# A ring of four U tiles in place of six in a decoder layer with expert retrieval

**Profiler page.** The page is one execution under the profiler, slowest core; times in us unless marked ns, Lnnn a source line. Parts: engine busy times, 40 slices in busy tenths (PEclk is TensorE's granted clock), DMA queues, the critical chain, the costliest instruction groups (busy, mean ns, idle before and its releaser), DMA issues.

```text
span 3084.9 us, 28074 instructions
## 1 busy us (share of the span) xinstructions
PE 1806.1 (59%) x9033; PEld 903.3 (29%) x9033; DVE 1953.8 (63%) x5181; ACT 407.5 (13%) x1087; POOL 1973.1 (64%) x2119
## 2 busy tenths in 40 slices
PE   6974666674566767556667654455555555454335
PEld 3742333342233334223334321122222222121001
DVE  1257666656666665576665566677777777777442
ACT  1022101011210101120110111001101111110001
POOL 0035666666666666676666667777677777776775
PEclk9986878886788788777888775666767766666567
DMA  9768999999999999999999999999999999999998
GB/s 336 255 237 331 406 406 406 407 406 410 408 404 398 407 407 395 413 405 407 407 403 404 404 410 402 400 402 414 386 402 399 413 403 402 407 395 372 413 413 345
DMA packets 372130, 1206.14 MB, mean 391 GB/s; under 512 B 38393, under 2 KB 86817, under 8 KB 371986
## 3 DMA queue, kind: packets, MB, share of 16 engines
q0 software_dynamic: 298336, 1083.65, 88.4%
q1 hardware_dynamic: 68610, 117.82, 10.6%
q10 hardware_dynamic: 5040, 2.90, 0.4%
HBM read 1195.46 MB, written 8.76 MB: 390 GB/s over the span
## 4 chain that ended last, share of the span: by engine, by line
DMA 34%; DVE 23%; POOL 17%; issue 9%; PE 9%; ACT 1%; POOLq 0%; ACTq 0%; DVEq 0%
DMA wide<-in_expert_u_dram,u_idx 14%; DMA v_all<-in_expert_v_dram,v_idx 14%; POOL v_all L1263 8%; DMA u_rows<-in_expert_u_dram,u_idx 7%; POOL wide L1251 6%; PE ps_y L2013 5%; DVE wide L1717 4%; POOL u_rows L1251 3%; DVE u_rows L1717 2%; PE ps_a L1955 2%; DVE pick L1670 2%; DVE pick L1676 1%; DVE pick_f L1681 1%; DVE top_i L1635 1%; DVE top_i L1642 1%
## 5 line engine op out<-in xcount | busy, mean ns | idle before, releaser
L2013 PE MATMUL ps_y<-v_all,spread 128*32 128x512 f32 x4032 | 827.4, 964 | 1083.0 <-DMA v_all<-in_expert_v_dram,v_idx 1071.5
L1263 POOL DMA_INDIRECT v_all<-in_expert_v_dram,v_idx x1008 | 953.6, 946 | 448.4 <-issue 276.0
L1717 DVE CUSTOM_DVE_ANT_0 wide<-wide,ps_x 128x1024 f32<-128x1024 f32 x684 | 823.2, 1219 | 591.7 <-DMA wide<-in_expert_u_dram,u_idx 557.9
L1251 POOL DMA_INDIRECT wide<-in_expert_u_dram,u_idx x684 | 647.4, 946 | 312.1 <-issue 169.1
L2013 PEld LDWEIGHTS ps_y<-v_all,spread 128*32 128x32 f32 x4032 | 162.8, 149 | 1523.0 <-issue 1502.9
L1717 DVE CUSTOM_DVE_ANT_0 u_rows<-u_rows,ps_x 128x1024 f32<-128x1024 f32 x340 | 410.7, 1219 | 267.6 <-DMA u_rows<-in_expert_u_dram,u_idx 253.3
L1251 POOL DMA_INDIRECT u_rows<-in_expert_u_dram,u_idx x340 | 321.4, 945 | 153.2 <-issue 83.6
L1955 PE MATMUL ps_a<-wide,h2T 128*128 128x256 f32 x1024 | 266.4, 418 | 9.9 <-ACT h2T L1369 5.4
L1955 PEld LDWEIGHTS ps_a<-wide,h2T 128*128 128x128 f32 x1024 | 210.2, 211 | 116.4 <-issue 75.8
L1825 PE MATMUL ps_m<-hT,w_ring 128*128 128x256 f32 x768 | 186.3, 397 | 0.0
L1825 PEld LDWEIGHTS ps_m<-hT,w_ring 128*128 128x128 f32 x768 | 149.9, 201 | 48.2 <-issue 28.7
(11 more groups left out here) (322 smaller groups left out, 1838.3 us busy)
## 6 DMA issues: line engine op xcount, KB each, us to landing
w_ring<-in_w_in_dram SPq DMA_DIRECT2D x60, 512.0 KB, 10.5
v_all<-in_w_ada_dram SPq DMA_DIRECT2D x24, 1024.0 KB, 8.1
v_all<-in_expert_v_dram,v_idx POOLq DMA_INDIRECT x1008, 8.9
w_ring<-in_w_out_dram SPq DMA_DIRECT2D x24, 512.0 KB, 10.7
wide<-in_expert_u_dram,u_idx POOLq DMA_INDIRECT x684, 8.9
wide<-in_w_in_dram SPq DMA_DIRECT2D x5, 2048.0 KB, 21.4
out_rows<-in_x_prompt_dram SPq DMA_DIRECT2D x13, 512.0 KB, 7.0
wide<-in_w_q_dram SPq DMA_DIRECT2D x1, 6144.0 KB, 24.3
```

The source lines that it names most:

```text
L1251: pool.indirect_dma_start(u_rows[g % URING][:, :], None, t["expert_u"][0], bass.IndirectOffsetOnAxis(ap=idx, axis=0)).then_inc(u_landed[g ...
L1263: pool.indirect_dma_start(home[:, :], None, t["expert_v"][0], bass.IndirectOffsetOnAxis(ap=idx, axis=0)).then_inc(landed, 16)
L1717: dve.tensor_tensor_reduce(rows[:, :], rows[:, :], x, 1.0, 0.0, ALU.mult, ALU.add, acc).then_inc(done, 1)
L2013: last = pe.matmul(ps_y[32 * j:32 * j + 32, c * HALF:(c + 1) * HALF], spread[n % 2][:, 32 * m:32 * m + 32], homes[j][0][:, c * HALF:(c + 1 ...
```

**Timings so far.**

| | us |
|---|---|
| median of 3 runs | 3088.81 (3087.04 to 3089.14) |
| the profiled execution's own time | 3086.82 |
| its span in the trace | 3084.9 |
| GpSimd busy | 1973.1 (64%) |
| VectorE busy | 1953.8 (63%) |
| TensorE matmul busy | 1806.1 (59%) |
| mean DMA traffic | 391 GB/s over the span |

**Reference program.**

```python
s = jnp.einsum('thpc,hpkc->thpk', q, sub_keys)
sv, si = lax.top_k(s, PEER_TOPK)
cand = sv[:, :, 0, :, None] + sv[:, :, 1, None, :]
cv, ci = lax.top_k(cand.reshape(tb, PEER_HEADS, PEER_TOPK * PEER_TOPK), PEER_TOPK)
...
expert = (i1 * N_KEYS + i2).reshape(tb, PEER_HEADS * PEER_TOPK)
g = jax.nn.softmax(cv, axis=-1).reshape(tb, PEER_HEADS * PEER_TOPK)
act = jax.nn.gelu(jnp.einsum('tkd,td->tk', expert_u[expert], xb), approximate=False)
return jnp.einsum('tk,tkd->td', g * act, expert_v[expert])
```

**Patch.** The U ring gets four places, all in `wide`. The two tiles that it gives up are replaced by two tiles of the same size, `more_rows`, that only the last V tiles use, so `tail_rows` keeps eight places: two in `yT`, two in `more_rows`, four of the U ring. The waits follow `URING`: a U gather now waits for the dot four tiles back.

```diff
-    URING = 6
+    URING = 4
...
-        u_rows = spare + [sb(f"u_rows{s}", [P, D]) for s in range(len(spare), URING)]
+        u_rows = spare[:URING]
+        more_rows = [sb(f"more_rows{s}", [P, D]) for s in range(2)]
...
-        tail_rows = [yT_flat[:, 0:D], yT_flat[:, D:2 * D]] + u_rows
+        tail_rows = [yT_flat[:, 0:D], yT_flat[:, D:2 * D]] + more_rows + u_rows
...
-            return tail_rows[m], tail_landed[m], (before if m >= 2 else 0) + j // (2 * RING) + 1
+            return tail_rows[m], tail_landed[m], (before if m >= RING - URING else 0) + j // (2 * RING) + 1
...
-        tail_landed = [sem(f"tail_landed{s}") for s in range(2)] + u_landed
+        tail_landed = [sem(f"tail_landed{s}") for s in range(RING - URING)] + u_landed
```

**After the run.** Change in run time: +8.5%.

With four U tiles the kernel takes 3346.98 us (median; 3346.17 to 3351.73) against 3088.97 us: 258 us more, a ratio of 1.0846 (95% interval 1.0833 to 1.086). The forecast was 3170 us.

A forecast was written before the change was run, and what follows sets the result against it. GpSimd issuing gathers and the DMA engines carrying them were taken to bound the kernel at nearly the same pace. 3089 plus 54 (late searches) plus 28 (earlier ones) gave 3171; predicted 3170 us, between 3112 and 3240.

The forecast's parts named there:

- the path and the sign: At head searches, GpSimd with four tiles stops two pairs, 5.0 us, earlier, V gathers stop too; slower, chance 0.89.
- Both reliefs: Faster landing returns 3.2 us a search in rounds 20 to 29; GpSimd's 11.7 us a round of slack helps earlier rounds.
- landing falls to about 6 us, which returns 3.2: U tiles after a search's hold land in about 6 us, not 9.2, leaving 1.8 us a search, 54 us for thirty.
- the slack of the earlier rounds: Before round 20, GpSimd has 91.1 - 79.4 = 11.7 us a round spare; forty searches cost 0.7 us each, 28 us.
- the tail: At the kernel's end, the two added tiles only keep its eight places; nothing counted.
- the strongest objection: At searches, landing falls by the whole 5.0 us to 4.2, DMA stays full, time stays 3089 us; within 0.2%: chance 0.08.

**Why the prediction was right in its path and wrong in its size.**

**The cause.** The kernel went from 3089 to 3347 us, 258 us slower (forecast: 3170, at most 3240), because VectorE's head searches, about 8 us each in one piece, free no U tile, and four tiles let GpSimd issue two pairs of gathers less than six before it must wait for a dot. V gathers wait behind the blocked U gather, and the DMA queue runs dry: in rounds of three searches the traffic from 2 to 4 us behind a search's end fell from 351 GB/s on average to 74, in rounds of two from 406 to 169. With the ring left at four and each search cut into four parts between dots, the kernel took 3121 us, 226 less; the same cut with six tiles gave 15 us (3072). So six and four tiles differed by 49 us in place of 258, and some 209 us hang on the length of that hold, and not on where the tiles lie or on a steady loop that is too short. Rounds without a search lost only 0.7 us each.

**Right: the path and the sign.** The forecast said that GpSimd would stop two pairs, 2 x 2.48 = 5.0 us, earlier at each search, with the V gathers behind. GpSimd's waits on dots rose from 6.2 to 20.6 us a round of three searches, 4.8 us a search; 4.3 of them are the stops at the search itself, which went from 1.9 to 6.2 us.

**Which steps failed.** The forecast then took back most of these 5.0 us and added 82 us in all: 54 for the thirty searches of rounds 20 to 29, 28 for the forty before. Measured were 129 in rounds 20 to 29, 119 in rounds 1 to 19, 9 up to the end of round 0 and 1.5 in the last two rounds. Both reliefs were sized too large.

**Wrong: "landing falls to about 6 us, which returns 3.2".** The step says that the queue drained by a stop lets tiles land sooner, so that fewer places are taken when the next search begins. It took 9.2 us as the landing time (from issue to data) before, from one tile issued just after a stop. That was no usual tile. Issues and landing in the late stretch (2300 to 2700 us), median us in the last column, before and after:

```profile
wide<-in_expert_u_dram,u_idx POOLq DMA_INDIRECT x102, 7.4
u_rows<-in_expert_u_dram,u_idx POOLq DMA_INDIRECT x50, 7.1
```

```profile
wide<-in_expert_u_dram,u_idx POOLq DMA_INDIRECT x130, 6.4
```

The 6 us was nearly right, but the start was 7.4, so landing returned 1.0 us and not 3.2. With that term the sum would have had 5.0 - 1.0 = 4.0 us a search in place of 1.8, 120 us for the thirty searches of the later rounds; they lost 10 x 12.86 = 129 us, 4.3 a search (the forecast: 54).

**Why landing did not fall further.** The first gather after the stop in the kernel after, issued at 2573.56 us into a queue that had nearly run out, was used at 2577.84: 4.3 us. The next, issued at 2576.04, was used at 2582.03: 6.0 us. So it is at the other stops: in rounds 20 to 29 the U gathers that follow a stop of over 2.5 us land in 4.3 and 5.8 us, and the next three in 6.2 to 6.4 (medians). So landing is back above 6 us by the third tile, while the next search begins 16 us or more behind the end of the last one. What GpSimd issues then, two tiles in 2.48 us (some 423 GB/s), is more than the DMA engines moved from 4 to 10 us behind a search, 314 GB/s on average; why they stayed below their usual 405 there was not found out. The Trainium skill's page "DMA: Bandwidth & Descriptors", section "Anatomy of one DMA — SWDGE (gpsimd) path", gives about 2.0 us plus bytes at 436 GB/s for one transfer; an estimate from it for 512 KB is 3.2 us. The 4.3 us lie 1.1 above it, with a V tile issued behind; no run here has a gather by itself.

**Wrong: the slack of the earlier rounds.** The forecast took a round of two searches at 91.1 us, of which GpSimd needs 79.4 to issue its gathers, set the 11.7 us between them against the new stops, and counted 0.7 us a search, a figure that it does not work out. Those rounds went from 90.4 to 96.7 us: 6.3 a round, 3.1 a search, and 119 us in all in place of 28. GpSimd's stops on dots grew by 14.8 us a round there; 8.8 of them are the stops at the two searches, 4.4 each. While GpSimd stood waiting for a dot, VectorE was in searches for 10.9 us a round (1.1 with six tiles), in dots for 7.9 (3.8) and idle for 2.9 (0.6); all its other work between dots, the mixing included, took 0.15. Of the 14.8 us, 7.3 were covered, as waits on TensorE went from 8.0 to 0.7. The rest was not: slack in a sum over a round helps only if the queue lasts through each stop, and in the 12 us behind a search's end the DMA engines moved 3,660 KB in place of 4,821, which at 405 GB/s is 2.9 us of transfer a search, or 5.7 of the 6.3 us a round. Another 9 us were lost before the end of the first round, which the forecast did not count: GpSimd's waits on dots there went from 23.3 to 41.5 us, and the parts were not separated further.

**Right: the tail.** The forecast counted nothing for the two tiles added for the last V rows, and they cost next to nothing: 75.3 us from the last round to the end, against 74.2.

**Where the strongest objection failed.** The forecast's best case for no loss was that landing falls by all of the 5.0 us, to 4.2. Single tiles after a stop do land in 4.3 us, but the median of the late stretch is 6.4, and the fourth and later tiles behind a stop are at 6.3 or more.

**A mechanism that could be taken for it.** The Trainium skill's page "SBUF — State Buffer", section "SBUF: two separate sides", warns that some VectorE copies lock GpSimd out while it writes descriptors. This trace does not show that as the cause: a U gather takes 946 ns on average in both kernels, and what grew is the idle time before it, which ends with a dot.

**Still open.** With searches in four parts, four tiles remain 49 us behind six. About half lies in rounds 1 to 19 (91.5 against 90.5 us each) and before them (281.5 against 274.8), half in rounds 20 to 29 (86.2 against 83.8); the rounds without a search differ by 0.3 us each. Whether VectorE's other holds do that, or a ring too short between holds, or the place in `wide`, was not tried.

**What to carry to other kernels.**

Size a ring by the longest time in which its consumer frees nothing plus the landing time, against the pace of the issuer, and not by the steady loop. Here that is about 8 + 7.4 us against 2.48 us a pair, some six tiles as an estimate; rounds without a search lost 0.7 us each with four tiles, and those with searches nearly all of the 258. The alternative to more tiles is to cut the consumer's hold: four parts of a search gave back 226 us with four tiles, and 15 with six, without another buffer. When a landing time enters a sum, take the median of the stretch, and judge a stop by whether the DMA queue outlasts it.

**What was not expected of the hardware.**

- The sum of waits says little about their cost. With four tiles, 645 us of waits on dots came with a loss of 258 us; with searches in four parts, 432 us of such waits came with a loss of 34, while the DMA engines kept 400 GB/s in rounds 1 to 19 (379 with whole searches).
- The cost is not linear in places: from six to five 84 us, from five to four 176. The first is partly paid out of waits that GpSimd had on TensorE (8.0 us a round with six tiles, 4.4 with five, 0.7 with four in the first nineteen rounds).
- Cutting the searches made the kernel with six tiles 0.5% faster (ratio 0.9948, 0.9931 to 0.9965), though its DMA engines had looked full: rounds 20 to 29 went from 400 to 408 GB/s. The mean hid a dip: from 2 to 4 us behind a search's end the traffic was 351 GB/s with whole searches, and 409 with parts.
